# Recurrent branch one head later: decays behind the second copy of probabilities, scan behind the next head's normalisation

**Profile.** How to read it: one execution, slowest core, us unless ns; L and a number is a source line. 1 busy time by engine, 2 the same in 40 slices (tenths; PEclk the granted TensorE clock), 3 DMA queues, 4 the chain that set the end, 5 groups by cost and what they waited for, 6 DMA issues and landing times.

```text
span 712.4 us, 9214 instructions
## 1 busy us (share of the span) xinstructions
PE 693.4 (97%) x3334; PEld 581.5 (82%) x3334; DVE 384.2 (54%) x625; ACT 336.9 (47%) x541; POOL 38.0 (5%) x42
## 2 busy tenths in 40 slices
PE   4999999999999999999999999999999999999996
PEld 4998888888887778888898888888888888888885
DVE  4676668888888886845733222232222243333346
ACT  6438578888788772323633333223332242233234
POOL 0000301111121200000000000000000000000000
PEclk9999999999999999999999999999999999999999
DMA  8242221112223226331332313313323223223103
GB/s 285 67 136 59 72 65 53 29 65 68 69 68 101 76 73 252 119 119 59 117 95 86 118 61 115 118 60 116 98 78 118 90 87 119 65 112 118 60 0 120
DMA packets 52949, 67.38 MB, mean 95 GB/s; under 512 B 4607, under 2 KB 43710, under 8 KB 52926
## 3 DMA queue, kind: packets, MB, share of 16 engines
q1 hardware_dynamic: 52910, 67.08, 28.4%
q10 hardware_dynamic: 16, 0.00, 0.0%
HBM read 64.98 MB, written 2.10 MB: 94 GB/s over the span
## 4 chain that ended last, share of the span: by engine, by line
PE 76%; DVE 9%; ACT 8%; issue 4%; DMA 1%; ACTq 0%; SPq 0%; DVEq 0%
PE ps L338 25%; PE ps L340 25%; PE ps L339 25%; DVE w_lo L292 2%; ACT w_hi L282 2%; ACT prob L609 1%; ACT f_hi L625 1%; DVE mx L937 1%; DMA raw<-in_w_in_dram 1%; DVE f_lo L957 1%; PE ps L1144 1%; ACT lru_m L630 1%; DVE store L913 1%; DVE store L911 1%; DVE store L910 1%
## 5 line engine op out<-in xcount | busy, mean ns | idle before, releaser
L292 DVE TENSOR_TENSOR w_lo<-raw,w_hi 128x1024 fp32r<-128x1024 f32 (+2 forms) x121 | 141.2, 1170 | 201.6 <-ACT w_hi L282 200.6
L338 PE MATMUL ps<-hT_hi,w_lo 128*128 128x512 f32 (+1 forms) x608 | 224.7, 370 | 1.6 <-DVE hT_lo L797 0.9
L339 PE MATMUL ps<-hT_lo,w_hi 128*128 128x512 f32 (+1 forms) x608 | 223.2, 367 | 0.0
L340 PE MATMUL ps<-hT_hi,w_hi 128*128 128x512 f32 (+1 forms) x608 | 223.0, 367 | 0.0
L282 ACT ACTIVATE w_hi<-raw 128x1024 fp32r<-128x1024 f32 (+2 forms) x121 | 120.0, 998 | 192.3 <-PE ps L340 185.6
L338 PEld LDWEIGHTS ps<-hT_hi,w_lo 128*128 128x128 f32 x608 | 114.6, 188 | 21.8 <-DVE w_lo L292 1.5
L340 PEld LDWEIGHTS ps<-hT_hi,w_hi 128*128 128x128 f32 x608 | 114.6, 189 | 18.9
L339 PEld LDWEIGHTS ps<-hT_lo,w_hi 128*128 128x128 f32 x608 | 114.7, 189 | 18.3
L339 PE MATMUL ps<-w_lo,f_hi 128*128 128x512 f32 x180 | 70.0, 389 | 0.0
L340 PE MATMUL ps<-w_hi,f_hi 128*128 128x512 f32 x180 | 70.0, 389 | 0.0
L338 PE MATMUL ps<-w_hi,f_lo 128*128 128x512 f32 x180 | 70.0, 389 | 0.0
(11 more groups left out here) (156 smaller groups left out, 764.9 us busy)
## 6 DMA issues: line engine op xcount, KB each, us to landing
raw<-in_w_in_dram SPq DMA_DIRECT2D x12, 1024.0 KB
raw<-in_w_ffn_gate_dram SPq DMA_DIRECT2D x11, 1024.0 KB
raw<-in_w_ffn_up_dram SPq DMA_DIRECT2D x11, 1024.0 KB
raw<-in_w_ffn_down_dram SPq DMA_DIRECT2D x11, 1024.0 KB
raw<-in_w_out_dram SPq DMA_DIRECT2D x4, 1024.0 KB
xt<-in_x_dram SPq DMA_DIRECT2D x4, 512.0 KB, 6.5
raw<-in_w_o_lru_dram SPq DMA_DIRECT2D x2, 1024.0 KB
raw<-in_w_o_attn_dram SPq DMA_DIRECT2D x2, 1024.0 KB
```

The lines of the kernel that those rows point to most:

```text
L292: last = nc.vector.tensor_tensor(split_view(w_lo, kind, t0 % 4), raw_view(kind, t0 // 2 % 2, t0 % 2), split_view(w_hi, kind, t0 % 4).bitca ...
L338: nc.tensor.matmul(dst, l_lo, r_hi, start=start, stop=False)
L339: nc.tensor.matmul(dst, l_hi, r_lo, start=False, stop=False)
L340: return nc.tensor.matmul(dst, l_hi, r_hi, start=False, stop=stop)
```

**Timings so far.**

- time, median of 3 runs: 714.04 us
- profiled execution, its own time: 714.55 us
- its span: 712.4 us
- TensorE (PE) busy: 693.4 us, 97%
- VectorE (DVE) busy: 384.2 us, 54%
- ScalarE (ACT) busy: 336.9 us, 47%
- GpSimd (POOL) busy: 38.0 us, 5%
- granted TensorE clock, mean: 0.998

**Reference program.**

```python
def attend(qb):
    sc = jnp.einsum('bqhd,bkhd->bhqk', qb, k).astype(jnp.float32) * scale
    p = jax.nn.softmax(sc, axis=-1).astype(v.dtype)
    return jnp.einsum('bhqk,bkhd->bqhd', p, v)
...
log_a = -LRU_C * r * jax.nn.softplus(-lam.astype(jnp.float32))[:, None, None, :]
a = jnp.exp(log_a)
mult = jnp.sqrt(-jnp.expm1(2.0 * log_a))
u = i * xc.astype(jnp.float32)[None] * mult
_, h_fwd = lax.associative_scan(_lin_combine, (a[0], u[0]), axis=1)
_, h_bwd = lax.associative_scan(_lin_combine, (a[1], u[1]), axis=1, reverse=True)
return (h_fwd + h_bwd).astype(xl.dtype)
```

**Patch.** In every head but the last, ScalarE runs the three decays between the second and the third copy of transposed probabilities, where the root stood, and runs the root at the end of the head. VectorE runs the squared multiplier at the end of the head, where the scan stood, and the scan behind the next head's normalisation. The last head keeps its order and takes the scan of head 6 as well. GpSimd adds, multiplies or turns a block's result one head later. VectorE's loop over the first four heads is written out.

```diff
--- before.py
+++ after.py
@@ -455,30 +455,27 @@
                 gated_input(0, n)
             pool.wait_ge(v_ready, NT)
             pool.wait_ge(sig_ready, 4 * NB)
-            head_values(0)
-            gated_input(1, 0)
-            decayed_input(0, 1, 0, NB + 1)
-            for h in range(1, NB):
-                pool.wait_ge(pv_done, h * NT)
+            def scanned(h):
+                n = h % NB
+                pool.wait_ge(scan_done, h + 2)
+                if h < NB:
+                    nc.gpsimd.tensor_copy(lru_h[:, n, :], lru_r[1][:, n, ::-1]).then_inc(turned, 1)
+                else:
+                    nc.gpsimd.tensor_tensor(lru_r[0][:, n, :], lru_r[0][:, n, :], lru_h[:, n, :], ALU.add).then_inc(hsum_ready, 1)
+                    pool.wait_ge(hsum_ready, n + 1)
+                    nc.gpsimd.tensor_tensor(lru_h[:, n, :], lru_r[0][:, n, :], lru_y[:, n, :], ALU.mult).then_inc(rec_full, 1)
+
+            for h in range(HEADS):
+                if h:
+                    pool.wait_ge(pv_done, h * NT)
                 head_values(h)
-                gated_input(1, h)
-                decayed_input(h, 1, h, h + NB + 1)
-
-            for n in range(NB):
-                pool.wait_ge(scan_done, n + 2)
-                nc.gpsimd.tensor_copy(lru_h[:, n, :], lru_r[1][:, n, ::-1]).then_inc(turned, 1)
-            with pool.Fori(0, NB - 1) as n:
-                pool.wait_ge(pv_done, n * NT + NB * NT)
-                head_values(n + NB)
-                decayed_input(n + NB, 0, n, 2 * NB)
-
-                pool.wait_ge(scan_done, n + NB + 2)
-                nc.gpsimd.tensor_tensor(lru_r[0][:, n, :], lru_r[0][:, n, :], lru_h[:, n, :], ALU.add).then_inc(hsum_ready, 1)
-                pool.wait_ge(hsum_ready, n + 1)
-                nc.gpsimd.tensor_tensor(lru_h[:, n, :], lru_r[0][:, n, :], lru_y[:, n, :], ALU.mult).then_inc(rec_full, 1)
-            pool.wait_ge(pv_done, (HEADS - 1) * NT)
-            head_values(HEADS - 1)
-            decayed_input(HEADS - 1, 0, NB - 1, 2 * NB)
+                if h:
+                    scanned(h - 1)
+                if h < NB:
+                    gated_input(1, h)
+                    decayed_input(h, 1, h, NB + 1 + h)
+                else:
+                    decayed_input(h, 0, h - NB, 2 * NB)
 
 
         @block.scalar
@@ -608,9 +605,16 @@
                     act.wait_ge(nb_ready, h * 2 + t // 2 + 1)
                     nc.scalar.activation(prob[:, t, :], ps[:, 4 + t, :], ACT.Exp, bias=nbias[:, t:t + 1], scale=SCALE,
                                          accum_out=psum_p[:, t:t + 1]).then_inc(e_ready, 1)
-                act.wait_ge(scan_done, h + 1)
-                decay_block(d, h - NB * (1 - d))
-
+                def decays():
+                    act.wait_ge(scan_done, h + 1)
+                    decay_block(d, h - NB * (1 - d))
+
+                def multiplier():
+                    act.wait_ge(m2_ready, h + 1)
+                    nc.scalar.activation(lru_m[:, :], lru_m[:, :], ACT.Sqrt).then_inc(mult_ready, 1)
+
+                if last:
+                    decays()
                 tile_used(act, h * 4 + T_HEAD + 2)
                 if not d:
                     act.wait_ge(turned, NB)
@@ -626,8 +630,9 @@
                     if kt == 1:
                         if not last:
                             split_hi(act, t0 + 2, dt)
-                        act.wait_ge(m2_ready, h + 1)
-                        nc.scalar.activation(lru_m[:, :], lru_m[:, :], ACT.Sqrt).then_inc(mult_ready, 1)
+                            decays()
+                        else:
+                            multiplier()
                     if last and kt == 1:
                         rec_hi(0)
                         rec_hi(1)
@@ -644,6 +649,8 @@
                     split_hi(act, t0 + 3, dt)
                 tile_used(act, h * 4 + T_HEAD + 3)
                 nc.scalar.activation(store[:, h * 2 + 1, :], ps[:, 3, :], ACT.Tanh, scale=0.5).then_inc(gl_ready, 1)
+                if not last:
+                    multiplier()
 
             act.wait_ge(decay_ready, 3)
             act.wait_ge(sig_ready, 16)
@@ -928,6 +935,13 @@
                 nc.vector.tensor_tensor(f_lo[:, FO + n, :], o_t[:, n, :], f_hi[:, FO + n, :].bitcast(F32),
                                         ALU.subtract).then_inc(ot_ready, 1)
 
+            def scan(h):
+                d = int(h < NB)
+                n = h - NB * (1 - d)
+                dve.wait_ge(u_ready, h + 1)
+                nc.vector.tensor_tensor_scan(lru_r[d][:, n, :], lru_a, lru_i[d][:, n, :], 0.0, ALU.mult,
+                                             ALU.add).then_inc(scan_done, 1)
+
             def head(h, h0, d, out_slice, pair, last=False):
                 t0, dt = T_HEAD + 4 * h0 + 4, (h - h0) * 4
                 n = h - NB * (1 - d)
@@ -947,8 +961,14 @@
                     dve.wait_ge(rs_ready, h * 4 + t + 1)
                     nc.vector.tensor_scalar(prob[:, t, :], prob[:, t, :], rsum[:, t:t + 1], None, ALU.mult).then_inc(p_ready, 1)
 
-                dve.wait_ge(exp3_ready, h + 1)
-                nc.vector.scalar_tensor_tensor(lru_m[:, :], r, 1.0, lru_t, ALU.add, ALU.mult).then_inc(m2_ready, 1)
+                def squared_multiplier():
+                    dve.wait_ge(exp3_ready, h + 1)
+                    nc.vector.scalar_tensor_tensor(lru_m[:, :], r, 1.0, lru_t, ALU.add, ALU.mult).then_inc(m2_ready, 1)
+
+                if h:
+                    scan(h - 1)
+                if last:
+                    squared_multiplier()
                 split_lo(dve, t0, dt)
                 if not last:
                     split_lo(dve, t0 + 1, dt)
@@ -974,16 +994,15 @@
                 if not last:
                     split_lo(dve, t0 + 3, dt)
 
-                dve.wait_ge(u_ready, h + 1)
-                nc.vector.tensor_tensor_scan(r, lru_a, lru_i[d][:, n, :], 0.0, ALU.mult, ALU.add).then_inc(scan_done, 1)
+                if not last:
+                    squared_multiplier()
+                else:
+                    scan(h)
 
             qk_lo(0)
             split_lo(dve, T_HEAD + 3)
-            with dve.Fori(0, NB // 2) as i:
-                for j in range(2):
-                    head(i * 2 + j, 0, 1, o_t[VD * j:VD * j + VD, i, :], i)
-            for h in range(NB, HEADS):
-                head(h, h, 0, o_t[VD * (h % 2):VD * (h % 2) + VD, h // 2, :], h // 2,
+            for h in range(HEADS):
+                head(h, h, int(h < NB), o_t[VD * (h % 2):VD * (h % 2) + VD, h // 2, :], h // 2,
                      last=h == HEADS - 1)
```

**Estimate beforehand.** TensorE, busy for 97% of the span, was taken to bound the kernel where the change acts. A gain of 1.4 us and a loss of 1.3 us summed to about zero: 713.9 us, range 711.8 to 716.2.

**Outcome.** The kernel now needs 0.61% more time.

The kernel takes 719.34 us, the median of 4 runs (718.76 to 720.09), against 714.26 us before in the same comparison: a ratio of 1.0061, 95% interval 1.0043 to 1.0080. It is 5.1 us slower. The span of the profiled execution went from 712.4 to 717.7 us (its own time: 719.77 us), so the two traces hold the whole loss (5.3 us).

A forecast was written before the change was run, and what follows sets the result against it.

The forecast's parts named there:

- unseen waits: TensorE's small waits across the heads: the change was to win back 0.2 us in each of seven heads, -1.4 us.
- one new wait: Head 4's tanh into the reused store waits for the last reversed copy: 1.5 us later for ScalarE, about 1.3 for TensorE.
- Head 4 costs about 1.3 us, as the tanh must wait for the last turned block: Copy, behind a scan after head 4's normalisation, ends near 169.0 us, where the tanh ran at 167.46; TensorE loses about 1.3.
- Two table loads and the root ahead of the exponentials may hold them back: Strongest slow case: exponentials a microsecond late in every head, TensorE waits 0.3 us in each; with head 4, 717.3 us.

**Why the prediction was wrong.**

The main cause first. The change moved the scan, and with it all that the scan's end releases, into the stretch between normalisation and weighted values, where VectorE has little time to spare before TensorE needs its next operands (0.47 us in head 1, with GpSimd's work behind the scans left out). Delays of three kinds came of it. With all three taken away at once the kernel took 712.42 instead of 719.34 us, and its heads 19.33 to 19.35 us each. Taken away singly they gave 716.76 us (a place of its own for the last head's decay), 717.01 us (without GpSimd's work behind the scans) and 718.09 us (head 4 waiting only for the blocks that it overwrites). Executions of one kernel differ by 1.3 to 3.0 us, so the size of each share is read from the traces, from head 0's transposes to the end. There the changed kernel takes 609.4 us, 5.5 us more than the kernel before. The decay's own place takes 3.1 us off, GpSimd's work left out 3.7, head 4's shorter wait 1.7, and all three 7.6: the last two overlap in heads 4 and 5. That is more than the 5.5 us lost, as leaving out GpSimd's work also takes away 1.9 us that it cost the old order.

**"TensorE bounds the kernel; the change can give back only its unseen waits, 1.4 us": the size was nearly right, the change does not give it.** The unseen waits were there: heads of 19.35 to 19.74 us, where 19.33 is possible, 1.8 us in seven heads. But they did not come from the scan ahead of the row maxima, nor from the decays. The old order with GpSimd's operations left out took 712.47 us against 715.22 us for the kernel before on the same chip, with heads of 19.33 to 19.37 us and the scan in its old place. In the kernel before, GpSimd's cast and gated input stretched VectorE's preparation of the queries (0.80 and 1.00 us for operations of 0.68 and 0.69), and TensorE waited 0.24 to 0.33 us ahead of the scores of heads 1 to 3. Ahead of the normalisation of heads 6 and 7 VectorE waited 0.35 us for a cast that stood behind GpSimd's sum and product.

**GpSimd was left out of the sum: this step failed.** The prediction moved VectorE's and ScalarE's operations, counted their times, and knew of "one new wait", that of head 4; GpSimd's moved work stood in it at nothing, without a reason. It did not ask what the end of the scan starts. It starts a copy, a sum or a product on GpSimd, and these now ran beside VectorE's weight splits: in head 1 a split of 0.28 us took 1.38, ending 0.15 us behind GpSimd's product. TensorE stood still for 0.33 to 0.76 us in heads 1, 2, 3, 5 and 6. With the scan left there and this work of GpSimd left out, all five gaps were gone, so the scan's 1.2 us alone would have cost nothing. The Trainium skill, "SBUF — State Buffer", section "Who interferes with whom", has the rule: a VectorE instruction with two inputs in SBUF (the working memory on the chip) contends with a GpSimd instruction that reads SBUF, over a port pair under an exclusive lock. This case's traces agree: the stretched operations have both inputs in SBUF, and VectorE's split with one input in PSUM, the memory of matrix products, kept its 0.68 us beside GpSimd's product of 136.53 to 138.27 us in the kernel before.

**The last head was taken to be untouched: this step failed too, and cost about as much.** The prediction names no cost there. In the last head the decays stayed ahead of the tanh, while the scan of the head before was moved behind this head's normalisation. Both use the same decay tile, so ScalarE waited 2.37 us for the scan, the weight splits and the transposed probabilities slid back, and TensorE stood 2.95 us. The granted clock then fell, to a mean of 0.92 and 0.91 in the two stretches of 10 us around (the lower of its two levels, 1.2 instead of 2.4 GHz, for part of them), which put matmuls mostly 0.43 instead of 0.23 us apart: seven starts, 1.4 us by the trace. With a tile of its own for that decay the wait was 1.09 us and the clock did not fall.

**"Head 4 costs about 1.3 us, as the tanh must wait for the last turned block": right, in cause and size.** The tanh waited 3.2 us, some of it in time that the moved decays had left free, and TensorE lost 1.35 us there. With the shorter wait the period from head 4 to head 5 fell from 20.80 to 19.34 us. The times that the estimate started from, 167.46 and 169.00 us, belong to head 3; head 4's tanh ran at 186.92 us, and as the heads are alike here the estimate carried over.

**"Two table loads and the root ahead of the exponentials may hold them back": it did not happen.** In head 5 the exponentials started 4.70 us ahead of the transposes, against 4.65 before, and waited 0.19 us for the row maxima, not for the table. All of this was still there in the run that took 712.42 us, with no head above 19.35 us. (The sum given for this case, 717.3 us, is 717.4: seven times 0.3 and 1.3 us on 714.04.)

The forecast of about zero thus rested on a gain that was not the new order's to give, and on one of three new costs.

Left open: GpSimd's work was only left out, not put elsewhere. Whether a place for it exists that costs neither order anything was not tried.

**What to carry to other kernels.**

An operation that is moved takes with it everything that its signal releases: follow the semaphore to the engines that were idle until then, and ask what they will run beside. Then look at the first and the last turn of a loop by themselves, because a shift by one turn makes an old-order and a new-order step share a buffer there. And before crediting an order with a gain, silence the suspected neighbour in both orders: here that alone was worth as much as the change hoped for.

**What the runs showed of the hardware.**

The blocking between VectorE and GpSimd goes both ways: when a squared multiplier and a split of 1.23 us on VectorE met a sum and a product of 1.28 us each on GpSimd, the split took 1.85 us, the sum 1.64 and the product 2.14. It shows as longer busy time and not as a wait: VectorE's 625 instructions took 390.3 instead of 384.2 us. A wait of 2.95 us on TensorE cost another 1.4 us in clock behind it, while waits of 1.2 us and less in the heads were followed by none of it.
